# First loads of a hybrid decoder trunk moved to SP's DMA queue, one after the other in the order of use

## The diff under test

All large first loads go out on SP's queue without a wait between them: the meta tokens, x in two loads of 128 rows instead of eight of 32, the first part of `w_in`, b (imaginary part first), c, and the second part of `w_in`. ACT's queue keeps only the small vectors; POOL's no longer loads c. The wait of TensorE for x counts one load per tile.

```diff
         @block.sync
         def _(sp):
-            for s in range(L):
-                t, r0 = s // 4, (s % 4) * CR
-                sp.dma_start(h_nat[r0:r0 + CR, t, :], x_steps[s]).then_inc(s_h[t], 16)
             sp.dma_start(h_nat[0:META, 2, :], a["meta_tokens"]).then_inc(s_h[2], 16)
-            sp.wait_ge(s_par, 16 * 2)
-            sp.wait_ge(s_cpar, 16 * 2)
-            for n in range(2):
-                sp.dma_start(in_slot(n), w_in[:, n]).then_inc(ring[n], 16)
+            for t in range(2):
+                sp.dma_start(h_nat[:, t, :], x_steps[4 * t:4 * t + 4]).then_inc(s_h[t], 16)
+            sp.dma_start(in_slot(0), w_in[:, 0]).then_inc(ring[0], 16)
+            sp.dma_start(b_raw[:, 1], a["s5_b_im"].rearrange("a g n h -> (a g) n h")).then_inc(s_par, 16)
+            sp.dma_start(b_raw[:, 0], a["s5_b_re"].rearrange("a g n h -> (a g) n h")).then_inc(s_par, 16)
+            sp.dma_start(c_nat[:, :, 0, :], a["s5_c_re"].rearrange("a g h n -> (a g) h n")).then_inc(s_cpar, 16)
+            sp.dma_start(c_nat[:, :, 1, :], a["s5_c_im"].rearrange("a g h n -> (a g) h n")).then_inc(s_cpar, 16)
+            sp.dma_start(in_slot(1), w_in[:, 1]).then_inc(ring[1], 16)
...
-            pool.dma_start(c_nat[:, :, 0, :], a["s5_c_re"].rearrange("a g h n -> (a g) h n")).then_inc(s_cpar, 16)
-            pool.dma_start(c_nat[:, :, 1, :], a["s5_c_im"].rearrange("a g h n -> (a g) h n")).then_inc(s_cpar, 16)
             pool.wait_ge(s_cpar, 16 * 2)
             pool.tensor_scalar(c_nat[:, :, 2, :], c_nat[:, :, 0, :], -1.0, None, ALU.mult).then_inc(s_cneg, 1)
             pool.tensor_scalar(c_nat[:, :, 1, :], c_nat[:, :, 1, :], -1.0, None, ALU.mult).then_inc(s_cneg, 1)
...
-            act.dma_start(b_raw[:, 0], a["s5_b_re"].rearrange("a g n h -> (a g) n h")).then_inc(s_par, 16)
-            act.dma_start(b_raw[:, 1], a["s5_b_im"].rearrange("a g n h -> (a g) n h")).then_inc(s_par, 16)
             act.dma_start(g_moe, a["norm_ffn"].rearrange("a (p k) -> p (a k)", p=P)).then_inc(s_gmoe, 16)
...
             for t in range(3):
-                pe.wait_ge(s_h[t], 16 * (4, 4, 1)[t])
+                pe.wait_ge(s_h[t], 16)
```

## The computation

```python
h = concatenate([meta, x], axis=1)                     # 272 tokens x 2048
hn = rms_norm(h, norm_mix)
# s5_mixer
u = (hn @ w_in).reshape(b, t, 128 groups, 16)          # w_in 2048 x 2048
dt = exp(log_dt); mag = exp(a_re * dt)                 # 128 groups x 64 states
abar_re, abar_im = mag * cos(a_im * dt), mag * sin(a_im * dt)
coef_re, coef_im = ...                                 # from abar, a_re, a_im
bbar_re = coef_re * b_re - coef_im * b_im              # 128 x 64 x 16
bbar_im = coef_re * b_im + coef_im * b_re
x_t = abar * x_(t-1) + bbar @ u_t                      # complex, by an associative scan
y_t = real(c @ x_t) + d_skip * u_t
vg = gelu(y) @ w_glu
h = h + vg[..., :D] * sigmoid(vg[..., D:])
# then the experts: top-1 group, top-2 of 8; 32 gated MLPs of 512
h = h + hier_moe(rms_norm(h, norm_ffn), ...)
return rms_norm(h, norm_final)[:, 16:]
```

## Where the time went without the edit

| | |
|---|---|
| time, median of 3 runs | 1476.82 us (1476.8 to 1478.25) |
| profiled execution, its own time | 1480.23 us |
| its span | 1478.5 us |
| granted TensorE clock, mean | 0.989 of full speed |
| PE busy | 1399.5 us (95%) |
| VectorE busy | 429.7 us (29%) |
| ScalarE busy | 251.7 us (17%) |
| GpSimd busy | 160.5 us (11%) |
| chain that ended last | PE 59%, DMA 27%, DVE 7%, issue 3% |

### Its profile

The page is one execution under the profiler, slowest core; times in us unless marked ns, Lnnn a source line. Parts: engine busy times, 40 slices in busy tenths (PEclk is TensorE's granted clock), DMA queues, the critical chain, the costliest instruction groups (busy, mean ns, idle before and its releaser), DMA issues.

```text
span 1478.5 us, 20358 instructions
## 1 busy us (share of the span) xinstructions
PE 1399.5 (95%) x8089; PEld 850.5 (58%) x8089; DVE 429.7 (29%) x804; ACT 251.7 (17%) x567; POOL 160.5 (11%) x307
## 2 busy tenths in 40 slices
PE   4999999799999999999999999999999999999995
PEld 2788888588888844544544544445445444453442
DVE  5789998101010311211211211112112111121013
ACT  4545556200000100000000000000000000000013
POOL 2137776400000000000000000000000000000000
PEclk9999999799999999999999999999999999999998
DMA  8156666469345278999999999999999999999993
GB/s 234 21 136 167 158 166 176 135 196 387 115 133 208 114 303 343 424 424 428 425 425 428 423 429 425 426 429 425 426 429 423 429 426 424 429 424 424 414 424 106
DMA packets 120551, 476.07 MB, mean 322 GB/s; under 512 B 29600, under 2 KB 84736, under 8 KB 87072
## 3 DMA queue, kind: packets, MB, share of 16 engines
q1 hardware_dynamic: 93888, 447.38, 75.2%
q10 hardware_dynamic: 17472, 17.93, 4.0%
q0 software_dynamic: 9136, 10.03, 3.3%
HBM read 467.81 MB, written 7.47 MB: 321 GB/s over the span
## 4 chain that ended last, share of the span: by engine, by line
PE 59%; DMA 27%; DVE 7%; issue 3%; POOL 1%; ACT 1%; SPq 1%; DVEq 0%; POOLq 0%; ACTq 0%
DMA arena<-in_moe_w_down 25%; PE bank L1140 19%; PE bank L1166 14%; PE bank L1053 13%; PE bank L849 3%; PE bank L1096 2%; PE bank L1111 2%; DMA arena<-in_meta_tokens 1%; PE bank L1219 1%; PE bank L840 1%; DVE arena L1445 1%; DVE arena L1452 1%; DVE arena L1443 1%; PE bank L966 1%; DVE arena L1438 1%
## 5 line engine op out<-in xcount | busy, mean ns | idle before, releaser
L1140 PE MATMUL bank<-arena 128*64 128x512 f32 x2048 | 447.7, 595 | 4.6 <-issue 3.0
L1140 PEld LDWEIGHTS bank<-arena 128*64 128x64 f32 x2048 | 148.9, 137 | 288.2 <-issue 286.2
L1166 PE MATMUL bank<-arena 128*64 128x512 f32 x960 | 209.3, 594 | 17.2 <-DMA arena<-in_moe_w_down 17.1
L1670 DVE TENSOR_TENSOR arena<-arena,bank 128x512 f32<-128x512 f32 x120 | 82.6, 688 | 444.4 <-PE bank L1111 444.4
L1053 PE MATMUL bank<-arena 128*128 128x256 f32 x896 | 196.8, 380 | 0.0
L1053 PEld LDWEIGHTS bank<-arena 128*128 128x128 f32 x896 | 169.2, 190 | 22.4
L849 PE MATMUL bank<-arena 128*128 128x272 f32 x512 | 151.1, 420 | 3.2 <-issue 3.2
L1166 PEld LDWEIGHTS bank<-arena 128*64 128x64 f32 x960 | 70.3, 137 | 145.7 <-issue 145.4
L1096 PE MATMUL bank<-arena 128*128 128x128 f32 x1024 | 119.7, 275 | 0.0
L1096 PEld LDWEIGHTS bank<-arena 128*128 128x128 f32 x1024 | 116.9, 192 | 0.8 <-issue 0.8
L1111 PE MATMUL bank<-arena 128*128 128x256 f32 x480 | 115.9, 392 | 0.0
(11 more groups left out here) (198 smaller groups left out, 909.8 us busy)
## 6 DMA issues: line engine op xcount, KB each, us to landing
arena<-in_moe_w_gate SPq DMA_DIRECT2D x64, 2048.0 KB, 18.9
arena<-in_moe_w_up SPq DMA_DIRECT2D x64, 2048.0 KB, 23.4
arena<-in_moe_w_down SPq DMA_DIRECT2D x64, 2048.0 KB, 26.0
arena<-in_s_w_glu SPq DMA_DIRECT2D x14, 2048.0 KB, 13.1
arena<-in_s_w_in ACTq DMA_DIRECT2D x6, 2048.0 KB, 10.5
arena<-in_s_w_in SPq DMA_DIRECT2D x2, 2048.0 KB, 11.2
arena<-in_s_w_glu ACTq DMA_DIRECT2D x2, 2048.0 KB, 11.4
u_dram<-arena SPq DMA_DIRECT2D x16, 136.0 KB, 2.0
```

Source lines behind the costliest of these rows:

```text
L1140: last = pe.matmul(bank[j % 2][SL * i:SL * i + SL, :], xg[:, KT // 2 * half + k, SL * (j % 2):SL * (j % 2) + SL], gu_slot((2 * g + i) % 8) ...
L1166: last = pe.matmul(bank[4 + c % 2][SL * i:SL * i + SL, :], hid[i][:, f, :], dn_slot(u % 8)[:, f % 2, 512 * c:512 * c + 512], start=(f == 0 ...
L1670: dve.tensor_tensor(two_k, two_k, bank[6 + k % 2][:, :], ADD).then_inc(s_acc, 1)
```

## Timing with the edit

Slower: a run takes 1.6% more time than it did.

The changed kernel takes 1500.18 us (median of 4 runs, 1499.17 to 1501.44) against 1477.13 us: 1.0155 times the time before, with a 95% interval of 1.0138 to 1.0173. It is 23 us slower, where 4 us less was forecast.

The account below looks back on a forecast made before the run. The prediction took the first 36 us, where TensorE waits, to bind, then VectorE's own chain: 3.5 us won at nat4 plus a little, say 4 us, so 1476.8 - 4.0 = 1472.8 us, range 1470.3 to 1476.2.

Parts of the forecast that it names:

- Alone in front, x and the meta tokens land at 11 to 12 us: First 36 us: of about 4.3 MB moved until 18.5 us, these 2.2 MB go first and land at 11 to 12.
- VectorE's chain then binds, and nat4 is transposed at about 28.5 us: Before the first product: VectorE's chain, 9.72 to 28.44 us, sets nat4's transposes at 28.5 instead of 32.0, 3.5 us won.
- About 4 us are won: Front end: 3.5 us from nat4 plus a little from log_dt's fewer DMA rivals and c's later negations, say 4 us.
- w_in's first part lands by about 20 us and b by about 25: Loads behind x: w_in's first part by about 20 us and b by about 25, before their uses.
- GpSimd's negations of c come later and leave VectorE's chain: Negations at 22.62 to 28.2 us, inside VectorE's chain, come later; part of a little gain beyond 3.5 us.
- The rest shifts as a whole: Kernel after the front end: hangs on it and should shift as a whole, 1476.8 - 4.0 = 1472.8 us.
- The other side that I had named: Front end: x's large packets delay log_dt by 4 us or more, c's negations hold VectorE's copies; about 1477.5 us.

## Looking back

### Why the prediction was wrong

**The main cause.** Loading x in two parts of 4 x 32 rows put all 256 rows on 4 of the 16 DMA engines. From 21 to 39 us the DMA share was 0.25 and the rate 81 GB/s, where the kernel before had moved 222 GB/s of x, b and c at full share from 3 to 12 us. So x landed at 39.15 us, and TensorE began its transposes of h 20.6 us later than before. It is shown from both sides: that edit alone, in the kernel before, cost 31 us (1508.65 us in one run, against 1477.68), and taking it alone out of the changed kernel, with x in eight loads of 32 rows again, gave 1474.54 us, against 1477.68 for the kernel before. With x in four loads of 2 x 32 rows, in the changed kernel, the share was 0.12 and the time 1512.39 us (one run). The Trainium skill, in "DMA: Bandwidth & Descriptors", section "Why a DMA increments its semaphore by 16 and not by 1", says that a DMA runs on the largest number of engines, 16 at most, that divides the slowest dimension larger than 1 of both its sides. The traces agree: a share of 0.25 for 4, 0.12 for 2, 1.03 for 32 and 0.92 for 128. It also says that loads issued from SP take the lowest-numbered engines; a share of 0.25, and not 0.5, with both loads issued by 2.63 us fits that, though no trace shows which engines were busy.

Part of the 37 us that x took from issue to landing is not explained by the number of engines alone: its 2.1 MB at 81 GB/s are 26 us, by estimate. From 6 to 18 us all engines were busy, and the first part of `w_in` was under way beside x. How much of the other 11 us that load cost was not tried.

**Step by step.**

- "Alone in front, x and the meta tokens land at 11 to 12 us": this step failed. I scaled bytes by the rate of the kernel before, as if it held for x in any form. It had been measured on other loads, x in parts of 32 rows among them. As the change had x, it landed at 39.15 us; with eight loads of 32 rows in the new order, at 13.98 us, still 2 us later than forecast; with two loads of 128 neighbouring rows (a kernel that leaves out the order of the tokens by steps) it took 6.9 us from issue. The sum also counted all 4.3 MB as moved until 18.5 us, though c's last load landed only at 22.62; at 222 GB/s the 2.2 MB would take 9.9 us, so this hardly moved the estimate.
- "VectorE's chain then binds, and nat4 is transposed at about 28.5 us": the mechanism is there once x comes in time. With the two loads of 128 neighbouring rows TensorE was done with h at 25.45 us, the nat4 transposes started at 29.18 and the first product at 33.52, and the kernel took 1475.0 us against 1478.42. With the eight loads `log_dt` landed at 8.13 us instead of 9.72, VectorE was done with nat4 at 23.83, and the transposes of h bound, until 27.45. In the changed kernel itself neither mattered: VectorE was ready at 33.02 us and waited for x.
- "About 4 us are won": in those two kernels, 3.4 and 3.1 us. The order and the queue, with x in eight loads, are worth 3.1 us (0.12 to 0.31%), about what was forecast for them, and the form of x's loads hid it. That the size came out so near is in part luck, as there x came 2 us later than in the sum, VectorE was ready 4.7 us earlier, and another wait bound.
- "w_in's first part lands by about 20 us and b by about 25": this failed with the same cause. The part of `w_in` landed at about 44.8 us, and the second b load was issued only at 39.09. Neither was what TensorE's first transposes waited for.
- "GpSimd's negations of c come later and leave VectorE's chain": partly. With the eight loads they moved out of the coefficients, but then met the step ahead of the first product, which took 1.49 us instead of 0.64 (0.64 again in the kernel where GpSimd was done before it). With the two loads of neighbouring rows they started at 23.52, inside the coefficients again.
- "The rest shifts as a whole": right. In the profiled executions, 20.6 us at the first product with `w_in` were 20.4 at the first expert product and 20.2 at the end of the span; the medians differ by 23.0, as the one profiled before the change was 3.1 us longer than its median.
- The other side that I had named, a late `log_dt`, did occur: it came at 16.59 us instead of 9.72. It cost nothing, as x came later still. The way in which the time did end on that side was not among those I had weighed.

### What to carry to other kernels

Before one load replaces several, look at the outermost dimension of both its sides: joined rows can carry more bytes a load and use fewer DMA engines. Read the DMA share of the stretch in which the load is alone; a flat 0.25 or 0.12 points to 4 or 2 engines. And a rate taken from a trace belongs to the form of the loads that gave it, so it may be carried to new loads only where that form stays.

### What the runs showed of the hardware that I had not expected

- SP was held at an issue while x was on few engines: 35.84 us at the first b load in the changed kernel, until x was about to land, against 8.40 us with x in eight loads. The first part of `w_in`, issued right behind x, had taken 0.48 us to issue. The late issue of b and c added nothing to the time here, as TensorE waited for x; but behind such a load a later issue can hold the whole queue.
- The time of a row was not the same in both forms: a share of 0.12 (2 engines) moved 52 GB/s from 36 to 51 us, and a share of 0.25 (4 engines) 63 GB/s from 21 to 24 us, rising to 97 from 33 to 36. A row took 0.39 us on two engines and 0.58 on four, other loads beside x included, so halving the outermost dimension cost 12 us (1512.39 against 1500.18) and not the 30 to 40 I had expected. What made the rate rise was not tried.
- With all or nearly all engines busy (a share of 0.9 to 1.03), the engines moved some 350 GB/s (3 to 9 us) while x came in as two loads of 128 neighbouring rows, and 212 GB/s (3 to 12 us) while it came in as eight loads of 32 rows, each row the eighth after the last. Whether the pitch in memory or the number of partitions of one load makes this difference was not tried.
